# Two banks in turn for the branch products of a merge, one bank for the spreading of query rows

**Profile.** The page is one execution under the profiler, slowest core; times in us unless marked ns, Lnnn a source line. Parts: engine busy times, 40 slices in busy tenths (PEclk is TensorE's granted clock), DMA queues, the critical chain, the costliest instruction groups (busy, mean ns, idle before and its releaser), DMA issues. The chain is left out here.

```text
span 1423.2 us, 27444 instructions
## 1 busy us (share of the span) xinstructions
PE 1204.9 (85%) x10100; PEld 813.7 (57%) x10100; DVE 802.0 (56%) x1167; ACT 228.5 (16%) x692; POOL 173.1 (12%) x149
## 2 busy tenths in 40 slices
PE   0656677999999577999999888989899799999996
PEld 0655566887888455544444466766556364665542
DVE  1444331298989973335544547676776948544123
ACT  0010041112121111233333410110000000000023
POOL 0000000120000000000000073144051422410000
PEclk9978879999999775699999999999999989998998
DMA  8898524267888632187767194466578767657620
GB/s 221 248 314 240 169 85 148 89 222 217 277 280 295 213 78 75 49 306 226 258 233 233 60 291 152 149 193 229 160 231 260 248 209 234 221 176 270 244 93 31
DMA packets 205900, 282.01 MB, mean 198 GB/s; under 512 B 21749, under 2 KB 126734, under 8 KB 205254
## 3 DMA queue, kind: packets, MB, share of 16 engines
q1 hardware_dynamic: 109958, 202.40, 43.0%
q10 hardware_dynamic: 89376, 60.01, 14.8%
q0 software_dynamic: 6432, 17.83, 3.8%
HBM read 273.26 MB, written 11.11 MB: 200 GB/s over the span
## 5 line engine op out<-in xcount | busy, mean ns | idle before, releaser
L1735 PE MATMUL bank<-xnT,e_wg 128*128 128x260 f32 x1152 | 282.9, 405 | 0.0
L1735 PEld LDWEIGHTS bank<-xnT,e_wg 128*128 128x128 f32 x1152 | 230.8, 203 | 54.5 <-issue 15.8
L585 PE MATMUL score_banks<-xnT,oT 128*128 128x260 f32 (+1 forms) x864 | 196.8, 386 | 8.4 <-DMA oT<-in_w_in 8.4
L1719 POOL DMA_INDIRECT d_slc<-in_cache_nsa_slc,selrow x128 | 154.8, 1210 | 273.5 <-PE score_banks L1811 234.1
L585 PEld LDWEIGHTS score_banks<-xnT,oT 128*128 128x128 f32 (+1 forms) x864 | 161.3, 189 | 38.4 <-DMA oT<-in_w_in 8.7
L249 PE MATMUL score_banks<-c_cols,c_w 64*64 64x64 f32 (+1 forms) x4096 | 97.2, 256 | 96.6 <-issue 58.3
L249 PEld LDWEIGHTS score_banks<-c_cols,c_w 64*64 64x64 f32 x4096 | 92.4, 168 | 101.2 <-issue 101.2
L299 DVE COPY c_cols<-oT 128x1024 f32<-128x1024 f32 x48 | 49.6, 1159 | 92.5 <-DMA oT<-in_cache_nsa_cmp 67.1
L1398 DVE TENSOR_REDUCE f_pt<-score_banks 128x2 f32<-128x512 f32 (+3 forms) x56 | 45.1, 805 | 80.0 <-PE score_banks L1319 78.0
L1743 PE MATMUL bank<-oT,e_wb 128*128 128x512 f32 x192 | 89.0, 607 | 0.0
L1363 PE MATMUL bank<-mt,rpast 128*8 128x512 f32 x320 | 59.9, 601 | 6.1 <-DMA mt<-in_cache_fox_kv 5.0
(11 more groups left out here) (390 smaller groups left out, 1447.1 us busy)
## 6 DMA issues: line engine op xcount, KB each, us to landing
mt<-in_cache_fox_kv SPq DMA_DIRECT2D x240, 256.0 KB, 3.8
d_kpage<-in_cache_fox_kv SPq DMA_DIRECT2D x96, 256.0 KB, 4.4
d_vpage<-in_cache_fox_kv SPq DMA_DIRECT2D x96, 256.0 KB, 3.6
oT<-in_cache_fox_kv SPq DMA_DIRECT2D x80, 256.0 KB, 3.8
e_wg<-in_w_in ACTq DMA_DIRECT2D x36, 512.0 KB, 5.1
oT<-in_cache_nsa_cmp SPq DMA_DIRECT2D x128, 128.0 KB, 3.8
oT<-in_w_in ACTq DMA_DIRECT2D x13, 1024.0 KB, 6.9
oT<-in_cache_nsa_cmp ACTq DMA_DIRECT2D x64, 128.0 KB, 3.7
```

The costliest lines, as they stand in the source:

```text
L585: last = nc.tensor.matmul(pj[ch.n % 2][i][0:ch.w, 0:NM if ch.mem else TH], w[:, c, ch.off:ch.off + ch.w], rhs, start=c == 0, stop=c == DC - 1)
L1719: nc.gpsimd.indirect_dma_start(out=slc[:, b % 2, n, :], out_offset=None, in_=k.cache_slc, in_offset=bass.IndirectOffsetOnAxis(ap=k.selrow[ ...
L1735: last = nc.tensor.matmul(gate_bank[n % 2][:, 0:TH], wg[product % WR][:, c, :], k.xnT[:, c, part * TH:(part + 1) * TH], start=c == 0, stop ...
```

**Old kernel.**

| | before |
|---|---|
| median of 3 runs | 1419.85 us (1419.55 to 1425.75) |
| the profiled execution: its time / its span | 1424.95 us / 1423.2 us |
| TensorE (PE) busy | 1204.9 us (85%) |
| VectorE (DVE) busy | 802.0 us (56%) |
| ScalarE (ACT) busy | 228.5 us (16%) |
| mean granted clock of TensorE | 0.915 |
| gate products, line 1735: busy | 282.9 us, 1152 instructions |
| branch products, line 1743: busy | 89.0 us, 192 instructions |

**Reference program.**

```python
def _merge(o_nsa, o_fox, o_mem, nsilu, fsilu, msilu, bgate, w_branch, w_out, g_post):
    B, T = o_nsa.shape[:2]
    br = jnp.stack([o_nsa * jax.nn.silu(nsilu), o_fox * jax.nn.silu(fsilu), o_mem * jax.nn.silu(msilu)], axis=2)
    z = jnp.einsum('btkw,kwd->btkd', br, w_branch)
    g = jax.nn.sigmoid(bgate.reshape(B, T, N_BRANCH, D_MODEL))
    merged = jnp.sum(g * z, axis=2)
    return _rmsnorm(jnp.einsum('btd,de->bte', merged, w_out), g_post)
```

**Modification.** The branch products alternate between two PSUM banks: a product waits until the one two before it was read. The second bank comes from the spreading of the query rows, which keeps one: each spread waits until the row before it was copied out. In step 0 the spread of the memory query moves behind slot 4, since the row before it is copied there only then.

```diff
-        row_bank, stat_bank, sum_bank, fv_bank = ps[0:2], ps[2], ps[3], ps[4]
-        gate_bank, z_bank = ps[5:7], ps[7]
+        row_bank, stat_bank, sum_bank, fv_bank = ps[0], ps[2], ps[3], ps[4]
+        gate_bank, z_bank = ps[5:7], [ps[7], ps[1]]
...
-                        te.wait_ge(e_free, product if n else 4)
+                        te.wait_ge(e_free, product - 1 if n else 4)
                         for c in range(4):
-                            last = nc.tensor.matmul(z_bank[:, :], wb[n % 2][:, c, :], k.oT[:, (n % 3) * 4 + c, :], start=c == 0, stop=c == 3)
+                            last = nc.tensor.matmul(z_bank[n % 2][:, :], wb[n % 2][:, c, :], k.oT[:, (n % 3) * 4 + c, :], start=c == 0, stop=c == 3)
...
                     te.wait_ge(qdiag_done, e + 1)
-                    after(te, q_in, e - 1)
-                    nc.tensor.matmul(row_bank[e % 2][:, :], k.ones, qdiag.rearrange("p c n -> p (c n)"),
+                    after(te, q_in, e)
+                    nc.tensor.matmul(row_bank[:, :], k.ones, qdiag.rearrange("p c n -> p (c n)"),
...
-                    if b < LASTB:
+                    if b and b < LASTB:
                         spread_query("mem", b + 1)
                     page_values(b, 2)
                     merge_until(b, 3)
                     page_values(b, 3)
                     merge_until(b, 4)
+                    if b == 0:
+                        spread_query("mem", b + 1)
                     page_values(b, 4)
                     softmax_step(b, 0)
...
-                    nc.vector.scalar_tensor_tensor(out=tmp if b else mt[:, d, :], in0=e[product % 2], scalar=1.0, in1=z_bank[:, :],
+                    nc.vector.scalar_tensor_tensor(out=tmp if b else mt[:, d, :], in0=e[product % 2], scalar=1.0, in1=z_bank[n % 2][:, :],
...
-                    nc.vector.tensor_copy(qrows_of[kind], row_bank[e % 2][:, :]).then_inc(q_in, 1)
+                    nc.vector.tensor_copy(qrows_of[kind], row_bank[:, :]).then_inc(q_in, 1)
```

**Outcome.** New time over old: 1.0226, so slower.

The kernel after the change took 1455.76 us (median of 4 runs, 1449.03 to 1460.22), the kernel before 1419.7 us beside it: a ratio of 1.0226, with a 95% interval of 1.0191 to 1.0262. It is slower, by 36 us, where 17 us were forecast; the time lies above the range.

The account below looks back on a forecast made before the run. In the merge stage (about 820 to 1340 us) TensorE and VectorE take turns setting the pace. Added waits of 33 us, less 15 absorbed, plus 1.5 for step 0, less 2 for value pages, were summed to 17 us: 1437 us, range 1424 to 1448.

Parts of the forecast that it names:

- No gain from the second branch bank: Merge stage, before the branch products: TensorE shows no wait for their reader, so no gain was booked.
- Some 5.5 us more standing ahead of the memory spread in each of six steps, 33 us in all: Memory spread, b = 1 to 6: waiting for the sparse-attention query's copy, not only its diagonal, adds 33 us of standing.
- The waits for the maxima hold 19.5 us in five places; at about 3 us each they take some 15: Before the transpose of the maxima: TensorE's existing waits absorb some 15 of the 33 us, which leaves 18.
- 2.4 us lost: Step from 970 to 1031 us: branch product ends near 1006.4, its reader began at 1004.10; 2.4 us lost, 3 absorbed.
- The start and step 0: 1.5 us booked: Step 0, spread moved behind slot 4: costs VectorE a round trip over TensorE, estimated at 1.5 us.
- 2 us taken off for the waits on value pages: Merge stage, waits on value pages: some 2 us taken off the added time.

**Why the time grew by twice what was forecast.**

**Main cause.** TensorE took its program in order (in the step looked at, the gate products behind the spread started only after it, at 1004.77 us against 1002.93), and with one bank for the spread rows the memory query's spread waits until VectorE has copied out the sparse-attention row, which it does only behind two window scores, some 5.5 us after the diagonal is ready. That wait alone, put into steps 3 to 6 of the kernel before with all its banks as they were, made it 25.8 us slower (1447.91 against 1422.1 us; ratio 1.016 to 1.0293). That is most of the 36 us.

**No gain from the second branch bank: right.** This was read from the trace of before, in which TensorE never stood before a branch product for its bank's reader. With the branch products put back into one bank and the rows left in theirs, the kernel took 1458.53 us, and with both as changed 1455.76 us: no difference in ranges of 1448 to 1462 us.

**Some 5.5 us more standing ahead of the memory spread in each of six steps, 33 us in all: right.** The trace after shows 32.9 us. By step it is 3.0, 5.7, 5.6, 5.6, 7.3 and 5.6 us, so that the sum comes out this close is luck in part.

**"The waits for the maxima hold 19.5 us in five places; at about 3 us each they take some 15": this is the step that failed.** TensorE's waits for VectorE's maxima, further on in each step, were to swallow 15 of the 33 us. That was spread evenly from the one step that had been looked at (step 2), where the wait did shrink by 3.0 us. The five waits were 6.90, 3.96, 5.63, 0.38 and 2.67 us, and the first is that of step 0, which is not among the six steps; steps 5 and 6 have none. Together the waits in steps 1 to 4 gave back 5.1 us (12.6 before, 7.6 after), where some 15 had been taken off. Two kernels show the two halves, each the kernel before with only the spread's wait added: in steps 1 and 2 it cost 3.5 us by the medians, which can't be told from nothing (ratio 0.999 to 1.0059), for 8.7 us of added standing; in steps 3 to 6 its 24.2 us of added standing cost 25.8 us. In the step looked at, the forecast had 2.4 us lost, and none were: besides the shorter wait, the gate products behind the maxima ran 2.9 us faster (10.09 us at a granted clock of 0.71 before, 7.23 us at 1.00 after).

**The clock after the standing: left out of the sum.** TensorE's work from the memory spread to the transpose of the maxima in step 3, by windows, first before, then after, then the same stretch after in three parts (columns: window, its length; busy us of PE, PEld, DVE, ACT, POOL with the number of instructions; granted clock; DMA share; GB/s).

```profile
1051.19:1065.64 14.45, 14.06 (x61) 6.84 (x61) 14.24 (x18) 0.84 (x3) 6.58 (x6) 1.00 0.58 178
```

```profile
1062.86:1080.35 17.49, 17.49 (x60) 7.47 (x61) 13.13 (x14) 0.84 (x3) 2.15 (x2) 0.75 0.38 123
...
1062.86:1070.26 7.40, 7.40 (x13) 0.79 (x13) 7.33 (x6) 0.00 (x0) 2.15 (x2) 0.50 0.14 43
1070.26:1074.69 4.43, 4.43 (x19) 3.49 (x16) 4.36 (x9) 0.00 (x0) 0.00 (x0) 0.83 0.53 167
1074.69:1080.35 5.66, 5.66 (x33) 3.19 (x33) 1.44 (x1) 0.84 (x3) 0.00 (x0) 1.00 0.58 193
```

The same work took 14.06 us of TensorE at full clock before and 17.49 us after 6.59 us of standing, since the first 7.40 us ran at a granted clock of 0.50, the lower of its two levels (1.2 GHz). So in this step the standing brought 3.4 us of slower products with it, and nothing behind it made up for either. The Trainium skill says in "TensorE: Matmul & The Clock Gate", section "What's actually happening", that the engine's clock falls to 1.2 GHz when it has idled and returns to 2.4 GHz once it has been busy; the 0.50 and 1.00 of these windows agree. The price is not the same each time: in the kernel before with the wait added in steps 3 to 6 alone, the same work took 15.36 us, at a granted clock of 0.88.

Over the whole stage (the lines of sums over nine windows, from the first spread to the last small value products; before, then after) slower and faster stretches partly even out:

```profile
sum 511.90, PE 464.30 PEld 308.95 DVE 328.81 ACT 39.11 POOL 154.23; mean PE 51.59 PEld 34.33 DVE 36.53 ACT 4.35 POOL 17.14
```

```profile
sum 544.10, PE 468.61 PEld 308.01 DVE 329.29 ACT 39.20 POOL 149.82; mean PE 52.07 PEld 34.22 DVE 36.59 ACT 4.36 POOL 16.65
```

The stage grew by 32.2 us: 4.3 us of it is TensorE at work for longer, 27.9 us is TensorE idle for longer. The idle time is what the waits add up to: those of the row spreads grew from 18.9 to 58.7 us, those for the maxima fell from 19.5 to 9.1, and those for value pages from 8.3 to 6.7.

**The start and step 0: 1.5 us booked, too little.** The forecast had counted a round trip in step 0 and nothing for the three spreads at the start, of which two now stand 1.5 us each for a copy. In the trace after, the stretch from the stage's first spread to the sum of the denominators of step 0 is 3.5 us longer than before. In the full change with the sparse-attention row copied out early into a second place, which takes away the waits of steps 1 to 6 and leaves these, it is 4.6 us longer, and the rest of the stage is not longer at all. That kernel took 1430.43 us, 8 us over before (interval 2 to 13); the part of the 8 us that its trace doesn't show is open.

**2 us taken off for the waits on value pages: not shown.** They fell from 8.3 to 6.7 us in the trace after, but with the rows' bank changed alone, where the spreads stand for the copies as in the full change (44.7 us against 46.5), they held 8.4 us.

**The sum, term by term.** In the traces the stage grew by 32.9 us of standing (33 forecast), less 5.1 for the maxima of steps 1 to 4 (15 forecast), plus 3.5 for the start and step 0 (1.5 forecast), less 1.6 for value pages (2 forecast), plus 2.6 of slower products behind step 0 (none forecast; TensorE's busy time from the sum of the denominators of step 0 to that of step 7): 32.3 us, where the forecast's terms come to 17.5. The other 3 of the 35 us between the two profiled executions lie outside the stage.

**What to carry to other kernels.**

A wait added to an engine that works in order costs what the idle time behind it *in the same step* doesn't cover. A total of idle time over a stage must be taken apart by step before anything is booked against it: here 16.5 of the 19.5 us lay in the first three of seven steps, and the steps in which the products filled that idle time paid in full. A standing that moves can also move a stretch at the lower clock, which here cost 3.4 us in one step and gave 2.9 us back in another. Before a buffer is moved from one use to another, look for the wait that each use shows in the trace: here one showed none, and the other's second buffer was what let the engine pass a copy that its reader does late.

**What the runs showed that was not expected.**

An added standing can be made good in two ways at once. In step 2 the memory spread starts 11.7 us late (1002.93 against 991.19) and line 1788 only 6.0 us late, which is the lag that the step began with. Of the 5.7 us returned, 2.8 are in the shorter wait for the maxima and the stretch before it; the other 2.9 are in the gate products right behind, before and after:

```profile
1006.76 10.09 PE L1735 MATMUL bank<-xnT,e_wg 128*128 128x260 f32 x32
```

```profile
1015.65 7.23 PE L1735 MATMUL bank<-xnT,e_wg 128*128 128x260 f32 x32
```

The same 32 products took 10.09 us behind 5.63 us of standing, at a mean granted clock of 0.71, and 7.23 us behind 2.59 us, at 1.00. Moving the idle time ahead of the spread spared the slow clock behind the maxima.

The other way round, the clock fell at a place that the change doesn't touch. The branch product behind the small value products of step 4 (line 1811, one column each), before and after:

```profile
1095.52 3.68 PE L1743 MATMUL bank<-oT,e_wb 128*128 128x512 f32 x8
```

```profile
1110.47 6.49 PE L1743 MATMUL score_banks<-oT,e_wb 128*128 128x512 f32 x8
```

The granted clock over them was 1.00 before and 0.56 after, though TensorE had not stood there in either. The stretch from line 1788 of step 3 to line 1820 of step 4 took 18.1 us before, and 21.4 us after, with the rows' bank alone, and with the wait in steps 3 to 6 alone; it took 19.8 us with the wait in steps 1 and 2 alone, and 18.1 us with the row copied out early. Why the clock falls there in four of these six kernels is open.
